# One fp32r gather of 320 columns per group of four experts, in a kernel of two transformer blocks

## The edit

The two gathers of a group become one. Masks of 320 columns (128 for the big expert, three times 64 for the small ones) lie in `side`, and `gather(g + 1)` runs at the end of the last small step of a group, eight chunks alternating between PSUM banks 2 and 3, each copied by ScalarE (`keep`) before its bank is used again. The tokens `pre` are split once into two fp32r parts, `pre_high` by ScalarE and `pre_low` by GpSimd, so that a chunk is four fp32r matmuls in place of two fp32 ones. The first group keeps two gathers, in fp32r. `pre_high` lies in the buffer of two parameter rows, which are therefore loaded after the experts. The masks `onehot_big` and `onehot_small` are still written, for the way back. Five semaphores are replaced by others that exist already, or their waits by the chained wait `link`.

```diff
-        pre = sb("pre", [P, TILES, D])
+        pre, pre_split = shared("pre", [P, TILES, D])
...
+            if name in LATE:
+                dve.wait_ge(sem("late_rows_loaded"), 16 * len(LATE))
+                return row_buf[:, n % 3, :]
             dve.wait_ge(row_full[n % 3], 16 * (n // 3 + 1))
             return row_buf[:, n % 3, :]
 
...
+            link(v, V.tensor_scalar(neg_upto, upto, -1.0, BIG, ALU.add, ALU.mult))
             v.wait_ge(*flag("gdn_ba_psum"))
...
-            v.wait_ge(sem("cmp_clear2"), 2)
+            V.memset(pc32, 0.0)
+            link(v, V.memset(hv4, 0.0))
             v.wait_ge(*flag("cmp_clear"))
...
             v.wait_ge(*flag("router_sorted"))
 
         def a_router(a):
+            a.wait_ge(sem("row_used"), places["row"]["ln2"])
+            for t in range(TILES):
+                a.wait_ge(sem(f"norm_x{t}"), count(NORMS, "rn2"))
+                A.copy(pre_high[t], pre[:, t, :]).then_inc(sem("moe_pre_high"), 1)
             a.wait_ge(*flag("router_top"))
             for t in range(TILES):
                 A.activation(weight[:, t, :], logit[:, t, :], ACT.Exp, bias=neg_top[:, t:t + 1]).then_inc(sem("router_exp"), 1)
...
 
 
-        xs_big, xs_small = scratch(0, KT, P), scratch(1024, KT, 3 * SMALL)
+        GROUP = P + 3 * SMALL
+        xs = scratch(0, KT, GROUP)
+        gather_hot = [side_split[:, t, 512 + 32 * t:512 + 32 * t + GROUP] for t in range(TILES)]
+        pre_high = [row_split[:, places["row"][name] % 3, :] for name in LATE]
+        pre_low = [pre_split[:, t, :] for t in range(TILES)]
         gate_c, lin_c = scratch(2560, STEP), scratch(3072, STEP)
...
+
+        def later_counter(n):
+
+            return lambda g, i: KT * (GROUPS - 1) * n + KT * (g - 1) + i
...
                     T.matmul(bank(first_bank + m), pick[:, which, :], bias_pair[:, m, :], start=True, stop=False,
                              skip_group_check=True)
 
-            def up_big(g, half_, r):
+            def up_big(g, half_, r, first=False):
                 pe.wait_ge(sem("moe_pick_big"), cnt(2, g, half_ + 1))
                 bias(2 * half_, PICK_0 + half_)
                 k = STEPS_OF * g
                 for c in range(4):
+                    if half_ == 0 and not first:
+                        pe.wait_ge(sem("moe_xs"), later(g, 2 * c + 2))
                     w = chunk(k, r + c)
                     for d in range(2):
                         for m in range(2):
-                            ins = T.matmul(bank(2 * half_ + m), xs_big[:, 2 * c + d, :], w[:, d, m * STEP:(m + 1) * STEP],
+                            ins = T.matmul(bank(2 * half_ + m), xs[:, 2 * c + d, 0:P], w[:, d, m * STEP:(m + 1) * STEP],
                                            start=False, stop=c == 3 and d == 1, skip_group_check=True)
                     ins.then_inc(sem("moe_used"), 1)
 
...
                                 ins = T.matmul(bank(first_bank + m)[at:at + SMALL],
-                                               xs_small[:, 2 * c + d, SMALL * (j - 1):SMALL * j],
+                                               xs[:, 2 * c + d, P + SMALL * (j - 1):P + SMALL * j],
                                                w[half_][:, d, m * STEP:(m + 1) * STEP],
...
                                 ins.then_inc(sem("moe_sum"), 1)
 
             def down_bias(banks):
-                pe.wait_ge(sem("b_down_loaded"), 16)
+                pe.wait_ge(sem("bias_loaded"), 48)
...
-            def gather_big(g):
-                pe.wait_ge(sem("moe_onehot_big"), cnt(1, g, 1))
+            def gathered_block(to, c, cols):
+
+                at = slice(c * P, (c + 1) * P)
+                for part in (pre_high, pre_low):
+                    for t in range(TILES):
+                        ins = T.matmul(to, part[t][:, at], gather_hot[t][:, cols], start=part is pre_high and t == 0,
+                                       stop=part is pre_low and t == 1)
+                return ins
+
+            def first_gather_big():
+                pe.wait_ge(sem("moe_hot"), cnt(2, 0, 1))
                 for f in range(2):
                     for c in range(4):
-                        at = (4 * f + c) * P
-                        for t in range(TILES):
-                            ins = T.matmul(bank(2 + f)[:, c * P:(c + 1) * P], pre[:, t, at:at + P], onehot_big[:, t, :],
-                                           start=t == 0, stop=t == 1)
+                        ins = gathered_block(bank(2 + f)[:, c * P:(c + 1) * P], 4 * f + c, slice(0, P))
                     ins.then_inc(sem("moe_gathered_big"), 1)
 
-            def gather_small(g):
-                pe.wait_ge(sem("moe_onehot_small"), cnt(1, g, 1))
+            def first_gather_small():
+                pe.wait_ge(sem("moe_hot"), cnt(2, 0, 2))
                 for f in range(4):
                     if f >= 2:
-                        pe.wait_ge(sem("moe_xs_small"), cnt(4, g, f - 1))
+                        pe.wait_ge(sem("moe_xs_small"), 4 * n + f - 1)
                     for c in range(2):
-                        at = (2 * f + c) * P
-                        to = view(bank((7, 5)[f % 2])[:, c * 192:(c + 1) * 192], (3, SMALL))
-                        for t in range(TILES):
-                            ins = T.matmul(to, pre[:, t, at:at + P], onehot_small[:, :, t, 0:SMALL], start=t == 0, stop=t == 1)
+                        ins = gathered_block(bank((7, 5)[f % 2])[:, c * 192:(c + 1) * 192], 2 * f + c, slice(P, GROUP))
                     ins.then_inc(sem("moe_gathered_small"), 1)
+
+            def gather(g):
+                pe.wait_ge(sem("moe_hot"), cnt(2, g, 2))
+                for c in range(KT):
+                    if c >= 2:
+                        pe.wait_ge(sem("moe_xs"), later(g, c - 1))
+                    gathered_block(bank(2 + c % 2)[:, 0:GROUP], c, slice(0, GROUP)).then_inc(sem("moe_gathered"), 1)
 
             def big(g, first=False):
                 k = STEPS_OF * g
-                pe.wait_ge(sem("moe_xs_big"), cnt(2, g, 2))
-                if not first:
+                if first:
+                    pe.wait_ge(sem("moe_xs_big"), 2 * n + 2)
+                else:
                     pe.wait_ge(sem("moe_read"), cnt(5, g, 0))
-                up_big(g, 0, 0)
+                up_big(g, 0, 0, first)
                 if not first:
                     pe.wait_ge(sem("moe_y_low"), cnt(5, g - 1, 4))
                     pe.wait_ge(sem("moe_onehotT"), cnt(4, g - 1, 4))
...
                 elif n == 0:
                     pe.wait_ge(*flag("router_sorted"))
                 turn(g, 0, 0)
-                if not first:
+                if first:
+                    first_gather_small()
+                else:
                     summed(k - 2, 3)
-                gather_small(g)
                 up_big(g, 1, 4 if first else 8)
-                pe.wait_ge(sem("moe_xs_small"), cnt(4, g, 3))
+                if first:
+                    pe.wait_ge(sem("moe_xs_small"), 4 * n + 3)
+                pe.wait_ge(sem("moe_onehot_big"), cnt(1, g, 1))
                 turn_onehot(onehot_big)
 
-            def small1(g, first=False, last=False):
+            def small1(g, first=False):
                 k = STEPS_OF * g + 1
                 pe.wait_ge(sem("moe_read"), cnt(5, g, 1))
-                pe.wait_ge(sem("moe_xs_small"), cnt(4, g, 4))
+                if first:
+                    pe.wait_ge(sem("moe_xs_small"), 4 * n + 4)
                 up_small(g, 1, 0)
                 pe.wait_ge(sem("moe_read"), cnt(5, g, 2))
                 pe.wait_ge(sem("moe_onehotT"), cnt(4, g, 1))
...
                 turn(g, 2, 0)
                 summed(k - 2, 3)
+                pe.wait_ge(sem("moe_onehot_small"), cnt(1, g, 1))
                 turn_onehot(onehot_small[:, 0])
-                if not last:
-                    gather_big(g + 1)
-
-            def small2(g, last=False):
+
+            def small2(g):
                 k = STEPS_OF * g + 2
-                if not last:
-                    pe.wait_ge(sem("moe_xs_big"), cnt(2, g + 1, 2))
                 up_small(g, 2, 2)
                 pe.wait_ge(sem("moe_y_low"), cnt(5, g, 2))
                 pe.wait_ge(sem("moe_read"), cnt(5, g, 3))
...
                 summed(k - 2, 3)
                 turn_onehot(onehot_small[:, 1])
 
-            def small3(g):
+            def small3(g, last=False):
                 k = STEPS_OF * g + 3
                 up_small(g, 3, 0)
                 pe.wait_ge(sem("moe_y_low"), cnt(5, g, 3))
...
                 turn(g, 4, 0)
                 summed(k - 2, 3)
                 turn_onehot(onehot_small[:, 2])
+                if not last:
+                    gather(g + 1)
 
             if n > 0:
                 pe.wait_ge(sem("moe_added"), sums_before(n, 0))
-            gather_big(0)
+            else:
+                pe.wait_ge(sem("moe_pre_low"), TILES)
+            first_gather_big()
             if n == 0:
                 pe_sorted(pe)
```

(95 more changed lines are left out.)

## What the kernel has to compute

```python
def moe(x, w_router, b_router, w_up, b_up, w_down, b_down):
    logits = (xf @ w_router + b_router).astype(jnp.float32)
    top_v, top_i = lax.top_k(logits, TOP_K)          # TOP_K = 4
    w = jax.nn.softmax(top_v, axis=-1)
    flat_e = top_i.reshape(-1)
    order = jnp.argsort(flat_e)
    sorted_e = flat_e[order]
    tok = order // TOP_K
    xs = xf[tok]
    h = lax.ragged_dot(xs, w_up, sizes) + b_up[sorted_e]
    g, lin = jnp.split(h, 2, axis=-1)
    act = minimum(g, 7) * jax.nn.sigmoid(1.702 * minimum(g, 7)) * (clip(lin, -7, 7) + 1.0)
    y = lax.ragged_dot(act, w_down, sizes) + b_down[sorted_e]
    y = y * w.reshape(-1)[order][:, None].astype(y.dtype)
    return jax.ops.segment_sum(y, tok, num_segments=n).reshape(B, T, D)

h = h + moe(rmsnorm(h, ln2), w_router, b_router, w_up, b_up, w_down, b_down)
h = h + (p @ w_ple) * jax.nn.sigmoid(rmsnorm(h, ln_ple) @ w_ple_gate)
return rmsnorm(h, ln_f)
```

## The kernel as it stood

| | value |
|---|---|
| median of 3 runs | 2080.33 us (2079.21 to 2081.05) |
| the profiled execution, its own time | 2080.17 us |
| its span in the profile | 2078.3 us |
| granted TensorE clock, mean | 0.967 of full speed |
| TensorE (matmul) busy | 1972.1 us, 95% |
| VectorE busy | 696.5 us, 34% |
| ScalarE busy | 428.5 us, 21% |
| GpSimd busy | 13.8 us, 1% |
| HBM read | 541.37 MB, 261 GB/s over the span |

### Its profile

The page is one execution under the profiler, slowest core; times in us unless marked ns, Lnnn a source line. Parts: engine busy times, 40 slices in busy tenths (PEclk is TensorE's granted clock), DMA queues, the critical chain, the costliest instruction groups (busy, mean ns, idle before and its releaser), DMA issues.

```text
span 2078.3 us, 23894 instructions
## 1 busy us (share of the span) xinstructions
PE 1972.1 (95%) x9490; PEld 1218.0 (59%) x9490; DVE 696.5 (34%) x973; ACT 428.5 (21%) x652; POOL 13.8 (1%) x21
## 2 busy tenths in 40 slices
PE   6999999999999989787899999999999999999997
PEld 4799887796599878664543444434444343444333
DVE  3655532674365531342212212132222212122122
ACT  0444332112254420252100101000110110011003
POOL 0000000000000000000000000000000000000000
PEclk9999999999999999667899999999999999999999
DMA  9444612103354552104489999899998999999990
GB/s 387 168 198 161 262 42 100 63 1 157 113 227 162 201 194 81 41 1 185 181 343 422 411 373 422 363 423 408 374 421 362 423 408 374 408 375 421 384 400 21
DMA packets 67812, 543.41 MB, mean 261 GB/s; under 512 B 7552, under 2 KB 7552, under 8 KB 10528
## 3 DMA queue, kind: packets, MB, share of 16 engines
q1 hardware_dynamic: 65296, 533.53, 63.0%
q0 software_dynamic: 2160, 7.87, 1.1%
q10 hardware_dynamic: 288, 1.05, 0.1%
HBM read 541.37 MB, written 1.05 MB: 261 GB/s over the span
## 4 chain that ended last, share of the span: by engine, by line
PE 91%; DVE 4%; ACT 2%; DMA 1%; issue 1%; POOL 0%; DVEq 0%; ACTq 0%; POOLq 0%
PE ps L1982 16%; PE ps L1968 11%; PE ps L1997 8%; PE ps L503 6%; PE ps L2011 5%; PE ps L907 3%; PE ps L1119 3%; PE ps L684 3%; PE ps L615 3%; PE ps L614 3%; PE ps L686 3%; PE ps L685 3%; PE ps L613 3%; PE ps L2073 2%; PE ps L1330 2%; PE ps L2060 1%
## 5 line engine op out<-in xcount | busy, mean ns | idle before, releaser
L1982 PE MATMUL ps<-ring,arena 128*64 128x512 f32 x1536 | 334.9, 594 | 0.0
L1982 PEld LDWEIGHTS ps<-ring,arena 128*64 128x64 f32 x1536 | 108.2, 137 | 214.3 <-issue 214.3
L2207 DVE TENSOR_SCALAR arena<-ps 128x512 f32<-128x512 f32 x40 | 27.7, 692 | 598.7 <-PE ps L1982 344.6
L1968 PE MATMUL ps<-ring,arena 128*128 128x512 f32 x512 | 223.8, 595 | 0.0
L739 DVE TENSOR_TENSOR ring_split<-ring,ring_split 128x1024 fp32r<-128x1024 f32 x128 | 154.3, 1223 | 118.3 <-ACT ring_split L788 118.3
L1997 PE MATMUL ps<-ring,arena 128*64 128x512 f32 x768 | 170.1, 595 | 0.0
L1968 PEld LDWEIGHTS ps<-ring,arena 128*128 128x128 f32 x512 | 97.9, 191 | 117.1 <-issue 115.7
L788 ACT CAST ring_split<-ring 128x1024 fp32r<-128x1024 f32 x128 | 131.5, 1046 | 139.9 <-PE ps L686 89.3
L2340 ACT ACTIVATE arena<-arena 128x512 f32<-128x512 f32 x40 | 25.2, 631 | 593.2 <-DVE arena L2207 593.2
L684 PE MATMUL ps<-arena_split,ring_split 128*128 128x256 f32 x512 | 143.8, 281 | 0.2 <-DVE ring_split L739 0.2
L685 PE MATMUL ps<-arena_split,ring_split 128*128 128x256 f32 x512 | 142.9, 279 | 0.0
(11 more groups left out here) (370 smaller groups left out, 2326.0 us busy)
## 6 DMA issues: line engine op xcount, KB each, us to landing
ring<-experts_dram SPq DMA_DIRECT2D x384, 1024.0 KB, 10.8
ring<-weights_dram SPq DMA_DIRECT2D x57, 2048.0 KB, 9.5
row_buf<-rows_dram POOLq DMA_DIRECT2D x15, 512.0 KB, 9.2
ring<-weights_dram SPq DMA_DIRECT2D x3, 1024.0 KB, 11.1
tab<-tables_dram SPq DMA_DIRECT2D x1, 2285.0 KB, 17.4
x<-tokens_dram SPq DMA_DIRECT2D x1, 1024.0 KB, 5.0
arena<-rows_dram SPq DMA_DIRECT2D x2, 512.0 KB, 18.9
xT<-weights_dram SPq DMA_DIRECT2D x1, 1024.0 KB, 6.8
```

What stands on the lines that cost most here:

```text
L1968: ins = T.matmul(bank(2 * half_ + m), xs_big[:, 2 * c + d, :], w[:, d, m * STEP:(m + 1) * STEP], start=False, stop=c == 3 and d == 1, skip ...
L1982: ins = T.matmul(bank(first_bank + m)[at:at + SMALL], xs_small[:, 2 * c + d, SMALL * (j - 1):SMALL * j], w[half_][:, d, m * STEP:(m + 1) * ...
```

## Expected

TensorE was taken to bound the expert stage, busy 124.87 of 126.78 us a group; 3.0 us saved in each of seven later groups made 21, the first group's about 1 us cost and gain offsetting, giving 2060 us, from 2054 to 2069.

## On the chip

The kernel needs nearly the same time, 0.48% less.

The changed kernel took 2069.03 us (median of 6 runs, 2065.77 to 2071.40) against 2079.77 us for the kernel before beside it (6 runs, 2073.78 to 2085.11). The ratio is 0.9952, with a 95% interval from 0.9932 to 0.9971: a gain of 10.7 us by the medians, where 20 were forecast. The spans of the two profiled executions are 2067.2 and 2078.3 us, 11.1 us apart. TensorE was busy for 1951.3 us instead of 1972.1, VectorE for 707.0 instead of 696.5, GpSimd for 17.4 instead of 13.8; the mean granted clock was 0.963 instead of 0.967.

The account below looks back on a forecast made before the run.

Parts of the forecast that it names:

- 3.0 us for each later group: Each of the later seven groups: 4.49 - 1.75 + 5.1 - 4.8 = 3.0 us saved, seven times 21.
- may cost 1 us: First group: the splitting on GpSimd and two more VectorE masks may add 1 us.
- gives about 1 back: First group: the shorter gather of the small experts saves about 1 us.
- 2.74 forecast: Later groups, big expert's fp32 gather removed: 3.74 us plus 0.75 us wait, less 1.75 us waiting on VectorE.
- 5.1 forecast: Later groups, three small experts' fp32 gather removed: of its 5.37 us about 5.1 delay the next product.
- The prediction's pace: New later gather: 32 fp32r matmuls of 320 columns at 0.15 us each, about 4.8 us a gather.
- about hide: New later gather: 0.6 us of matmuls on the other bank about hide each ScalarE copy and its handover.
- the least: Later groups: DMA needs 0.96 x 126.78 = 121.7 us a group; the group was to fall to 123.8 us.
- The way to a slower kernel: Later gathers: the two banks do not overlap, 9.6 us a gather, 13 us lost, 2093 us; 3% for slower.
- The late rows: Parameter rows loaded after the experts: they load under a tail that is not waiting for them.
- The five merged semaphores: Semaphores replaced or merged: they give nothing.

## Review

### Why the prediction was half right

The forecast was 2060 us, from 2054 to 2069; the kernel took 2069.03, against 2079.77 before. The gain was 10.7 us, about half of the 20 forecast.

**The main cause of the outcome.** The change gained 18.5 us in the seven later groups of experts and lost 6.5 us at the opening of the first group. The forecast, 20 us less in all with 3.0 us for each later group and nothing for the opening, had the mechanism of the gain right. The step that failed is the opening: the splitting on GpSimd and two more masks "may cost 1 us", and the shorter small gather "gives about 1 back". It measured 6.5 us, because two things were left out: GpSimd held up two VectorE instructions (3.1 us), and TensorE's clock stayed at 0.50 through the first gather and the selection behind it (3.0 us). A second, smaller miss lies within the gain: matmuls on the other bank do not quite hide a copy, so that a later gather took 5.45 us and not 4.8.

| part of the profiled span | before | after | difference | forecast |
|---|---|---|---|---|
| start to VectorE's selection of the experts | 991.41 | 991.67 | +0.26 | 0 |
| from there to the first small step | 54.52 | 61.04 | +6.52 | 0 |
| to the first small step of the last group | 889.49 | 870.96 | -18.53 | -21 |
| to the end | 142.88 | 143.53 | +0.65 | 0 |
| span | 2078.3 | 2067.2 | -11.1 | -21 |

**The opening, first half: VectorE is held by GpSimd.** The prediction put the split of the tokens on GpSimd, with two more masks, at 1 us. The split itself ends in time (991.72 to 996.36, and the first gather starts at 1000.08), but the prediction did not ask what VectorE does meanwhile. Two short instructions of the selection, one with a single fp32 input of 128x2 and one with two inputs in SBUF, took 1.77 and 1.75 us in place of 0.17 and 0.23. Adding only two such GpSimd subtractions to the kernel before reproduced both times to the hundredth and put the experts' start back by 3.08 us; moving the split to where VectorE has nothing to do removed them. Not every VectorE instruction is held. Far earlier in the kernel before, a GpSimd multiplication of 4.53 us runs beside a VectorE addition that has one of its inputs in PSUM, and this one takes 1.22 us, as a like one without GpSimd beside it does:

```profile
385.89 1.22 DVE L1086 TENSOR_TENSOR ring<-ring,ps 128x1024 f32<-128x1024 f32 x1 [3.94 <-PE ps L921]
...
393.02 4.53 POOL L1281 TENSOR_TENSOR arena<-arena,par 128x2048 f32<-128x2048 f32 x1 [135.25 <-ACT arena L1006]
...
394.51 1.22 DVE L1079 TENSOR_TENSOR arena<-arena,ps 128x1024 f32<-128x1024 f32 x1 [0.51 <-PE ps L921]
```

The Trainium skill, "GPSIMD Engine Reference", section "1. Specifications", lists GpSimd's interfaces to SBUF as shared with VectorE, with contention for instructions in a 2-port mode or with two SBUF inputs. By that rule, the trace agrees for the second instruction, which has two inputs in SBUF, while the replacement instructions between the two, each with one input, kept their 0.1 to 0.2 us; in which mode the first one ran, no run here shows.

**The opening, second half: TensorE's clock.** In every profile the granted clock is 0.50 (1.2 GHz) through the router. In the three kernels with an fp32 first gather (the one before, the one before with the extra GpSimd work, and the changed one with its first group left in fp32) it rose to full speed (2.4 GHz) within that gather, 3.1, 3.0 and 6.2 us after its start. In the four with the fp32r gather it rose in none; it rose only some 3 us into the first upward product. That made the gather 6.86 us long instead of 5.14, and the selection's matmuls behind it 5.79 instead of 4.50: 3.0 us. That price is not fixed, as it hangs on how early the clock rises: at 6.2 us, the fp32 gather took 6.61 us. The clock dropped to 0.50 once more, for 3.4 us, in the gather of the small experts, so that this one, shorter by its instructions, took 5.65 us from the transposes to the next bias matmuls against 5.54 before; the 1 us that the prediction gave back there never came. The first guess, that the clock fell behind because TensorE had rested longer, was wrong: with the extra 3.1 us of rest and an fp32 gather the clock rose as before, and without them and with an fp32r gather it did not. Doubling the fp32r gather to 64 matmuls, 13.68 us without a gap, left it at 0.50 throughout. The Trainium skill, "TensorE: Matmul & The Clock Gate", section "What's actually happening", has the clock set by how busy the engine has been, and activity release it. Here the measurement decides: busy time in the profile, 13.68 of 13.68 us, did not release it, and fp32 matmuls of the same 128 columns did. The two kinds of gather differ in the type and in the numbers they multiply (the tokens, or their two parts); which of these keeps the clock down was not tried.

**The later groups: the gain as forecast, with one wait left out.** The two fp32 gathers went as forecast: the one at the end of the first small step freed 2.8 us (2.74 forecast, since 1.54 us of waiting for VectorE's row pick took its place), the one inside the big step 5.15 (5.1 forecast). The new gather took 5.45 us, not 4.8. The prediction's pace was right, 0.147 us for a matmul of 320 columns, but it judged that 0.6 us of matmuls on the other bank "about hide" a copy. A bank comes round every second chunk. Two chunks of four matmuls are 8 x 0.147 = 1.18 us, but a bank, counted from the start of its chunk, is free again only after the matmuls, the handover to ScalarE, the copy (0.43) and the way back: 1.34 us (the first chunk starts at 1383.62, the third at 1384.96). ScalarE's copies in the changed kernel show it, as that third chunk starts right behind the end of the first copy, at 1384.91:

```profile
1384.48 0.43 ACT L2395 COPY arena<-ps 128x320 f32<-128x320 f32 x1
1385.07 0.43 ACT L2395 COPY arena<-ps 128x320 f32<-128x320 f32 x1 [0.16 <-PE ps L2074]
1385.85 0.43 ACT L2395 COPY arena<-ps 128x320 f32<-128x320 f32 x1 [0.35 <-PE ps L2074]
```

With a third bank the gather took 4.78 us and the seven groups 4.4 us less. The seven groups fell short of the forecast by 2.5 us: the second bank's lateness cost 4.4 to 4.6 (seven times 0.65), and the rest of the groups was some 2 us better than forecast; the two removed gathers account for 0.6 us of that, and no run shows where the remainder comes from.

**The bounds.** The DMA was not reached: a group of 124.20 us shows a DMA share of 0.98, which makes the same 121.7 us that the prediction named as the least, and TensorE waited for no weights. The way to a slower kernel, two banks that do not overlap at all and 9.6 us a gather, was far off.

**The end and the rows loaded late.** The late rows cost nothing that shows. The 0.65 us of the last part are again the clock: the 16 matmul instructions of `p @ w_ple` took 9.18 us at a mean of 0.76 against 8.46 at 0.82. In the other profile with the old gathers they took 8.53 us, in the other four with the new one 9.27 to 9.74; why, no run here shows. The five merged semaphores left no trace.

**How sure this is.** The stages are read from single profiled executions, in which a stretch repeats well where the clock is the same: the seven groups took 889.49 and 889.50 us in the two kernels with the old gathers, and 870.96, 870.96, 870.84 and 870.70 in the four with the new one over two banks. The whole times agree: 2069.0 us with the change, 2065.1 with the split moved, 2065.6 with the third bank, 2063.5 with the first group in fp32. The intervals of the last three overlap, so their order is not settled by them, and only that of the last (0.9898 to 0.9931 of the time before) lies just clear of the changed kernel's (0.9932 to 0.9971). A kernel with several of these together was not tried.

### What to carry to other kernels

Work put on GpSimd because it is idle is only free if VectorE has no instructions of the kinds it holds up at that time (here one with both inputs in SBUF, and one short one with a single input); look at what VectorE does beside it, and move it to where VectorE waits. Before counting on two buffers, add up the whole circle (produce, hand over, copy, hand back) and compare it with the time that the other buffer gives: here 1.34 us against two chunks of 0.59 was too much, and three buffers sufficed. Where TensorE's clock is at its lower level, replacing fp32 matmuls by fp32r ones can keep it there, so price a stage at both levels.

### What the runs showed of the hardware

- GpSimd's elementwise subtraction of 128x1024 fp32 elements took 2.3 us and held a VectorE instruction of 128x2 elements until it had ended: 1.77 us in place of 0.17, in every profile in which the two met (three of three). The next one held up one of 128x64 elements with two inputs in SBUF in the same way, 1.75 us in place of 0.23. A VectorE addition of 128x1024 with one input in PSUM kept its 1.22 us beside a GpSimd multiplication.
- 64 fp32r matmuls of 128 columns, each with a new stationary tile, ran without a gap for 13.68 us at a granted clock of 0.50; with 32 fp32 instructions of 128 columns, on the tokens as a whole, it rose to full 3.0 to 6.2 us after their start, in three profiles of three.
- At 0.50 an fp32r matmul of 128 columns took 0.214 us (13.68 over 64) and an fp32 instruction of 128 columns the same (27 in the first 5.80 us of a gather that was at 0.50 for so long, 0.215). A product of two fp32r parts has as many instructions as one fp32 matmul has in the profile, so at 128 columns and this clock the split saves nothing.
